# Opening of a projection stage: token transposes by chunk into eight PSUM banks, first weight slot split over three engines

### What does this kernel compute?

```python
D_MODEL = 1024; N_META = 16; SEQ = 256; DEC_BATCH = 8; DEC_SEQ = 4    # 272 + 32 = 304 tokens
CONV_CH = 3072                                                        # 24 blocks of 128 columns

def rmsnorm(x, w):
    x32 = x.astype(F32)
    y = x32 * lax.rsqrt(jnp.mean(x32 * x32, axis=-1, keepdims=True) + EPS)
    return (y * w.astype(F32)).astype(x.dtype)

# mixer(rmsnorm(x, norm_mix[l]), ...):
    p = jnp.einsum('btd,dc->btc', h, w_in).astype(F32)
    qkv, z, b_a, a_a, q_b, k_b, v_b, r_b, lr, g_a, g_b = split_cols(p)
    xc = jnp.concatenate([conv_buf.astype(F32), qkv], axis=1)
    conv = cw[0] * xc[:, 0:T]
    for i in range(1, CONV_W):
        conv = conv + cw[i] * xc[:, i:i + T]
    qkv = jax.nn.silu(conv)
```

### What does the change do?

The transposes run chunk by chunk: all eight pieces of chunk 0, then of chunk 1, then of chunk 2, into eight PSUM banks, with three filler matmuls behind each of the first two chunks. `xT_done` is signalled once, at the end. The rounding of the first weight slot is split: ScalarE rounds the first half between its second and third eviction, GpSimd rounds and subtracts the second half in the middle of its masks, and VectorE subtracts the first half behind its fifth piece. `first_block` waits for each half where it needs it, and the 24 transposes of the convolution history move from ahead of block 0 to its inside, before piece 5.

```diff
--- before.py
+++ after.py
@@ -279,16 +279,22 @@
             ins = self.nc.tensor.matmul(self.psum[b][:, 0:NT], lo[:, j, c], xh(j), start=False, stop=(j == KB - 1))
         ins.then_inc(self.unit_done, 1)
 
-    def first_block(self, pe, HI, arriving):
+    def first_block(self, pe, HI, arriving, halves, between):
 
         h, lo = (w.rearrange("p (j c) -> p j c", j=KB) for w in (HI[0], self.LOW[:, 0, :]))
         pe.wait_ge(self.w_hi, 1)
         for j in range(KB):
+            if j == KB // 2:
+                pe.wait_ge(halves["hi_b"], 1)
+            if j == 5:
+                between()
             pe.wait_ge(arriving, j + 1)
             self.nc.tensor.matmul(self.psum[0][:, 0:NT], h[:, j, 0:128], self.hH[:, j, :], start=(j == 0), stop=False)
             self.nc.tensor.matmul(self.psum[0][:, 0:NT], h[:, j, 0:128], self.hL[:, j, :], start=False, stop=False)
         pe.wait_ge(self.w_lo, 1)
         for j in range(KB):
+            if j == KB // 2:
+                pe.wait_ge(halves["lo_b"], 1)
             ins = self.nc.tensor.matmul(self.psum[0][:, 0:NT], lo[:, j, 0:128], self.hH[:, j, :], start=False, stop=(j == KB - 1))
         ins.then_inc(self.unit_done, 1)
 
@@ -298,7 +304,7 @@
 STORED_DELTA = 16 * (2 + HA + 1)
 STORED_GLA = STORED_DELTA + 16 * 5
 A1 = 8576
-WARM = 24
+WARM, BRIDGE = 24, 3
 
 
 def front(k):
@@ -329,14 +335,14 @@
     WSH, WSL = k.carve_r(23728, KB * 48, KB, 48), k.carve_r(24112, KB * 48, KB, 48)
     ROW = k.carve(24496, 256, 16, 16)
     SPREAD = k.carve(21376, 2048, 16, 128)
+    HALF = SW // 2
     RS = k.carve(14136, NT)
     HIST = [k.psum[4][:, 24 * b:24 * b + 24] if b < 21 else k.psum[3][:, 304 + 24 * (b - 21):328 + 24 * (b - 21)] for b in range(NCB)]
     s = named(nc, "front", """x0_in x1_in x2_in nm_in ws_in par_in late_in sc_in ident_ready mask_ready row_ready spread_ready rstd_ready xn_ready xT_done hH_ready xT_evac
         wsh_ready ws_ready small_done smT_ready small_ready
         hist_done hist_ready conv_ready conv_silu last_ready last_done last_evac sq_ready ssum_done rs_ready rb_done
         qk_ready vT_done vT_evac kT_done kT_evac par_done par_ready g_ready gsum_done gsum_ready lr_done lr_ready
-        act_c dve_c pool_c""")
-    TB = (1, 2, 6, 7)
+        hi_b lo_b act_c dve_c pool_c""")
     ctx = ExitStack()
     block = ctx.enter_context(nc.Block())
 
@@ -405,6 +411,10 @@
         keep(U, [[1, 128]], 0, -1)
         keep(SL, [[-1, 128]], -1, 1)
         keep(SU, [[1, 128]], -1, -1)
+        k.arrived(pl, 0)
+        nc.gpsimd.tensor_copy(HI[0][:, HALF:], k.ring[:, 0, HALF:]).then_inc(s["hi_b"], 1)
+        pl.wait_ge(s["hi_b"], 1)
+        nc.gpsimd.tensor_tensor(k.LOW[:, 0, HALF:], k.ring[:, 0, HALF:], HI[0][:, HALF:], ALU.subtract).then_inc(s["lo_b"], 1)
         blocks(BLK, 16)
         for M, m in zip(PAIR, (16, 32, 64)):
             v = M.rearrange("p (a h b) -> p a h b", h=2, b=m)
@@ -479,10 +489,12 @@
             link(nc.scalar.activation(ss[0:l, c:c + 1], ss[0:l, c:c + 1], ACT.Ln, scale=1.0 / D, bias=epsc[0:l, :]))
             nc.scalar.activation(rstd[0:l, c:c + 1], ss[0:l, c:c + 1], ACT.Exp, scale=-0.5).then_inc(s["rstd_ready"], 1)
         act.wait_ge(s["nm_in"], 16)
+        act.wait_ge(s["xT_done"], 1)
         for j in range(KB):
-            act.wait_ge(s["xT_done"], j + 1)
-            nc.scalar.activation(hH[:, j, :], psum[TB[j % 4]][:, 0:NT], ACT.Copy, scale=nm[:, j:j + 1]).then_inc(s["hH_ready"], 1)
-        k.high_part(act, 0, HI)
+            nc.scalar.activation(hH[:, j, :], psum[j][:, 0:NT], ACT.Copy, scale=nm[:, j:j + 1]).then_inc(s["hH_ready"], 1)
+            if j == 1:
+                k.arrived(act, 0)
+                nc.scalar.activation(HI[0][:, 0:HALF], k.ring[:, 0, 0:HALF], ACT.Copy).then_inc(k.w_hi, 1)
         act.wait_ge(s["ws_in"], 48)
         nc.scalar.activation(WSH, wsm, ACT.Copy).then_inc(s["wsh_ready"], 1)
         k.high_part(act, 1, HI)
@@ -607,9 +619,11 @@
                                     rstd[0:l, c:c + 1], None, ALU.mult).then_inc(s["xn_ready"], 1)
         for j in range(KB):
             dve.wait_ge(s["hH_ready"], j + 1)
-            nc.vector.scalar_tensor_tensor(hL[:, j, :], psum[TB[j % 4]][:, 0:NT], nm[:, j:j + 1], hH[:, j, :],
+            nc.vector.scalar_tensor_tensor(hL[:, j, :], psum[j][:, 0:NT], nm[:, j:j + 1], hH[:, j, :],
                                            ALU.mult, ALU.subtract).then_inc(s["xT_evac"], 1)
-        k.low_part(dve, nc.vector, 0, HI)
+            if j == 4:
+                dve.wait_ge(k.w_hi, 1)
+                nc.vector.tensor_tensor(k.LOW[:, 0, 0:HALF], k.ring[:, 0, 0:HALF], HI[0][:, 0:HALF], ALU.subtract).then_inc(k.w_lo, 1)
         dve.wait_ge(s["wsh_ready"], 1)
         nc.vector.tensor_tensor(WSL, wsm, WSH, ALU.subtract).then_inc(s["ws_ready"], 1)
         k.low_part(dve, nc.vector, 1, HI)
@@ -693,19 +707,20 @@
         pe.wait_ge(s["ident_ready"], 1)
         for _ in range(WARM):
             mm(psum[0][:, 0:128], ident, ident, start=True, stop=True)
-        for j in range(KB):
-            if j >= 4:
-                pe.wait_ge(s["xT_evac"], j - 3)
-            for c in range(3):
-                if j == 0:
-                    pe.wait_ge(s["xn_ready"], c + 1)
-                ins = tr(psum[TB[j % 4]][:, T0[c]:T0[c] + L[c]], XN[0:L[c], c, 128 * j:128 * j + 128], L[c])
-            ins.then_inc(s["xT_done"], 1)
-        pe.wait_ge(s["sc_in"], 16)
-        for b in range(NCB):
-            ins = tr(HIST[b], SC[0:24, 128 * b:128 * b + 128], 24)
-        ins.then_inc(s["hist_done"], 1)
-
+        for c in range(3):
+            pe.wait_ge(s["xn_ready"], c + 1)
+            for j in range(KB):
+                ins = tr(psum[j][:, T0[c]:T0[c] + L[c]], XN[0:L[c], c, 128 * j:128 * j + 128], L[c])
+            for _ in range(BRIDGE if c < 2 else 0):
+                mm(psum[0][:, NT:NT + 128], ident, ident, start=True, stop=True)
+        ins.then_inc(s["xT_done"], 1)
+
+        def histories():
+
+            pe.wait_ge(s["sc_in"], 16)
+            for b in range(NCB):
+                ins = tr(HIST[b], SC[0:24, 128 * b:128 * b + 128], 24)
+            ins.then_inc(s["hist_done"], 1)
         def parameters():
 
             pe.wait_ge(s["xT_evac"], KB)
@@ -770,7 +785,7 @@
             if b >= 3:
                 pe.wait_ge(s["hist_ready"], b - 2)
             if b == 0:
-                k.first_block(pe, HI, s["xT_evac"])
+                k.first_block(pe, HI, s["xT_evac"], s, histories)
             else:
                 k.block_of_slot(pe, b // 2, b % 2, b % 3, HI)
             if b == 0:
```

### What did one profiled run look like?

One profiled execution on the slowest core, in us unless ns is written; L12 is line 12 of the kernel. 1 busy time (PEld: TensorE's weight loads), 2 busy tenths in 40 slices (PEclk: granted clock), 3 DMA queues, 4 the chain that ended last, 5 costly groups with the idle time before them and its releaser, 6 DMA issues. The chain is left out here.

```text
span 920.2 us, 16205 instructions
## 1 busy us (share of the span) xinstructions
PE 859.5 (93%) x6828; PEld 715.1 (78%) x6828; DVE 407.1 (44%) x690; ACT 303.4 (33%) x604; POOL 211.0 (23%) x242
## 2 busy tenths in 40 slices
PE   8999988989799989999899999997999999999984
PEld 6988877979786979865699999997996566666451
DVE  4688874444423533154485422672341232232223
ACT  6585555323134137333264444233101001010003
POOL 8611316656120101101242007755000000000000
PEclk7999999999966889999799999999989999999997
DMA  8934106100001369601494545440579999999991
GB/s 225 308 97 136 47 1 169 30 1 2 1 7 47 92 208 306 197 10 47 165 307 143 180 140 181 138 143 41 184 315 368 421 420 420 422 420 421 420 397 56
DMA packets 98021, 175.51 MB, mean 191 GB/s; under 512 B 9076, under 2 KB 84436, under 8 KB 85605
## 3 DMA queue, kind: packets, MB, share of 16 engines
q1 hardware_dynamic: 97944, 174.42, 53.0%
HBM read 163.13 MB, written 10.95 MB: 189 GB/s over the span
## 5 line engine op out<-in xcount | busy, mean ns | idle before, releaser
L277 PE MATMUL ps<-rounded,rounded 128*128 128x304 f32 x632 | 198.0, 313 | 4.1 <-PEq L1320 1.6
L279 PE MATMUL ps<-rounded,rounded 128*128 128x304 f32 x632 | 193.4, 306 | 0.0
L278 PE MATMUL ps<-hL,rounded 128*128 128x304 f32 x504 | 154.8, 307 | 0.0
L277 PEld LDWEIGHTS ps<-rounded,rounded 128*128 128x128 f32 x632 | 121.6, 192 | 17.2 <-issue 13.1
L279 PEld LDWEIGHTS ps<-rounded,rounded 128*128 128x128 f32 x632 | 121.8, 193 | 0.0
L265 POOL TENSOR_TENSOR rounded<-ring,rounded 128x2048 fp32r<-128x2048 f32 x16 | 73.4, 4586 | 198.7 <-ACT rounded L259 143.6
L265 DVE TENSOR_TENSOR rounded<-ring,rounded 128x2048 fp32r<-128x2048 f32 x32 | 74.7, 2333 | 59.6 <-ACT rounded L259 59.3
L278 PEld LDWEIGHTS ps<-hL,rounded 128*128 128x128 f32 x504 | 97.8, 194 | 0.1
L259 ACT ACTIVATE rounded<-ring 128x2048 fp32r<-128x2048 f32 x48 | 91.4, 1909 | 18.4 <-PE ps L279 16.2
L1131 PE MATMUL ps<-arena 128*128 128x128 f32 (+1 forms) x576 | 64.7, 277 | 1.5 <-DVE arena L1036 1.1
L1131 PEld LDWEIGHTS ps<-arena 128*128 128x128 f32 (+1 forms) x576 | 62.2, 192 | 3.1 <-DVE arena L1036 1.8
(11 more groups left out here) (404 smaller groups left out, 1546.5 us busy)
## 6 DMA issues: line engine op xcount, KB each, us to landing
ring<-in_w_in SPq DMA_DIRECT2D x36, 1024.0 KB, 8.2
ring<-in_expert_w_gate SPq DMA_DIRECT2D x16, 1024.0 KB, 20.9
ring<-in_expert_w_up SPq DMA_DIRECT2D x16, 1024.0 KB, 15.9
ring<-in_expert_w_down SPq DMA_DIRECT2D x16, 1024.0 KB, 23.9
arena<-in_expert_w_down SPq DMA_DIRECT2D x12, 1024.0 KB, 21.2
arena<-in_expert_w_gate SPq DMA_DIRECT2D x12, 1024.0 KB, 21.4
arena<-in_expert_w_up SPq DMA_DIRECT2D x12, 1024.0 KB, 24.3
ring<-in_w_proj_a SPq DMA_DIRECT2D x4, 1024.0 KB, 5.1
```

Of the source, the lines that this page charges most:

```text
L277: self.nc.tensor.matmul(self.psum[b][:, 0:NT], h[:, j, c], xh(j), start=(j == 0), stop=False)
L278: self.nc.tensor.matmul(self.psum[b][:, 0:NT], h[:, j, c], xl(j), start=False, stop=False)
L279: ins = self.nc.tensor.matmul(self.psum[b][:, 0:NT], lo[:, j, c], xh(j), start=False, stop=(j == KB - 1))
```

### What were the times without the change?

| what | value |
|---|---|
| time, median of 3 runs (lowest, highest) | 918.2 us (916.18, 928.0) |
| span of the profiled execution | 920.2 us |
| busy share of the span | PE 93%, VectorE 44%, ScalarE 33%, GpSimd 23% |
| warm-up matmuls of TensorE | 2.69 to 9.90 us |
| first normalized chunk ready, third ready | 8.5 us, 12.0 us |
| token transposes, first start to last end | 9.73 to 17.9 us |
| ScalarE's eviction, VectorE's subtraction, of one piece | 0.51 us, 0.53 us |
| block 0 on TensorE | 20.82 to 26.99 us |
| spacing of 304-column matmuls in block 0, in the small projections | 0.25 us, 0.14 us |
| GpSimd's subtraction of a whole slot (128 x 2048), mean | 4.59 us |
| GpSimd's last-row copy of block 3 | 44.68 us |

### Did it help?

Run time went up by 0.68%.

The changed kernel takes 927.8 us (median of 15 runs, 920.4 to 936.0) against 920.4 us for the kernel before (15 runs, 916.2 to 929.1). The ratio is 1.0068, with a 95% interval of 1.0038 to 1.0098: slower by 0.7%, where 0.3% faster was forecast. (Disturbed executions are left out of every ratio and of the times of the first stage alone; medians and ranges of the whole kernel name all.)

A forecast was written before the change was run, and what follows sets the result against it. The norm's ScalarE and VectorE chain bounds up to 12 us, then TensorE at the lower clock. Block 0 2.2 us earlier (4.8 at full clock), less 0.5 for GpSimd, was put at about 2.5: 918.2 to 915.7 us, range 912 to 919.5.

The forecast's parts named there:

- GpSimd term: GpSimd's masks end some 4.6 us later, at 42.2 us; ScalarE may wait in block 3: half a microsecond lost.
- the shift goes through: Behind block 0: ScalarE and VectorE start per-block work with its end, so the 2.2 us gain carries on.
- The opening itself: Up to block 0's end: transposes end near 13.8 us, block 0 starts at 16.1, ends near 24.8, 2.2 us earlier.
- The sum: Whole kernel: about 2.5 us earlier, from 918.2 to 915.7 us, after half a microsecond taken off.
- the case at full clock: Block 0 with TensorE at the full clock: ends near 22.2 us, 4.8 us earlier.
- the named way to the other side: Small projections: clock falls later, 24 matmuls cost 2.7 us more; with GpSimd's lateness 919.5 us; no separate chance given.
- The base: Opening of the kernel before, from its trace: block 0 ends at 27.0 us, lower clock up to about 26.6.

The follow-up runs named there:

- the repeated comparison: The changed kernel measured once more, nothing further changed, against the kernel before: ratio 1.0071 (1.0037 to 1.0105).

### Why was the prediction wrong?

The prediction was a time of 915.7 us, 2.5 us faster: block 0 of the projection ends 2.2 us earlier, that shift goes through to the end, and half a microsecond is lost to GpSimd's later masks. Measured: slower by 0.7%, about 6 us. The step that failed is the middle one with its GpSimd term, "the shift goes through, less half a microsecond".

**The main cause that the runs show is GpSimd: 1.6 us of the loss by the clearest comparison, and about half of it by the ratios.** The change gives GpSimd half of the first weight slot ahead of its masks. Behind the masks stand its copies of each block's last rows, and ScalarE needs the first of these before it can reuse a buffer when it takes the result of block 3. That first copy moves from 37.8 to 44.4 us. With GpSimd's part given back the whole kernel's ratio to the kernel before fell from 1.0071 to 1.0035 (0.9995 to 1.0075), which halves it but isn't clear of either value. Compared at the same mean clock (an estimate by a straight line of time against mean granted clock), the changed kernel was 2.9 us slower than before and without GpSimd's part 1.3 us; the difference of 1.6 us is clear of noise (about 0.5 to 2.7). The stage that was changed, run alone, takes 149.9 us against 146.4 before, and some 2.3 us of that remain at the same mean clock.

The traces show how it works. In five of them without GpSimd's part ScalarE takes the result of block 23 at 96.2 us after block 1 starts, whatever the opening did. In six with it that distance is 96.2 to 101.6 us, longest where block 1 starts earliest. With the filler matmuls taken out of the changed stage, block 1 starts at 26.9 us and block 23 comes at 125.9 us, exactly where it comes with a block 1 at 29.7 us, and 1.3 us behind an unchanged stage whose block 1 started at 28.45. Five of the six have block 23 at 82.1 to 82.4 us behind GpSimd's first copy. With TensorE's idle gap filled too and the opening at full clock, the wait for GpSimd was 4.95 us and the stage took 152.5 us. So the changed stage cannot turn a faster opening into time. In the traces of the changed kernel itself, whose block 1 starts at 29.7 to 30.05 us, the wait costs only 0 to 0.5 us; that it costs more in executions with an earlier block 1 is argued from the other traces and not seen in a trace of this kernel.

**Step by step.**

- *The opening itself: right.* Transposes over near 13.8 us (14.1), block 0 begun at 16.1 (16.09), histories hidden. Block 0 ended at 25.4 us where 24.8 was forecast and 27.0 had been measured, so it won 1.6 of the 2.2 us, at the lower clock.
- *The sum: not made from its terms.* 2.2 us less half a microsecond is 1.7 us. The 2.5 us hold some weight on the case at full clock (4.8 us), which the prediction doesn't state and which no trace of the changed kernel shows.
- *"So the shift goes through": wrong.* In the pair of traces block 1 starts only 0.65 us earlier, and block 23 comes only 0.1 us earlier. The first part went because the lower clock reached into the small projections, up to 27.5 us. That was the named way to the other side (2.7 us; the trace shows about 1). It isn't what sets the changed stage's time: with the fillers out the lower clock was over by 23 us, with the gap filled there was none in the opening, and the stage still took 149.8 and 152.5 us beside 149.9.
- *GpSimd: mis-sized, and the step that failed with it.* Its masks were to end at 42.2 us and to cost half a microsecond. They ended at 44.23 us. The sum took two halves of at most 2.3 us (measured 1.04 and 2.35) and left out that GpSimd, which runs its program in order, would stand idle for 3.73 us until the weights had landed. Half a microsecond is what the traced execution lost. But the cost isn't fixed: of ScalarE's wait about 1 us is won back by slack behind, and all above it is paid. In the traced changed kernel a wait of 1.5 us cost 0.5; behind an earlier block 1 a wait of 3.9 us cost 2.8.
- *The base: one trace.* The forecast took block 1 at 30.70 us as the kernel's own. Two other executions of the unchanged opening had it at 28.98 and 28.45 us, since the clock came back earlier; three traces of the changed opening have 29.71 to 30.05. The traced execution was a poor one, and the 2.2 us of block 0 were measured against it. Over these few traces the changed opening isn't ahead at block 1 at all.

The Trainium skill ("TensorE: Matmul & The Clock Gate", Part 1) says that the gate's observation runs free of the kernel's start, so the transition point varies. The traces agree that it varies: the same unchanged opening had its clock back at 23.2 us in one execution and at 26.5 in another. The Trainium skill ("GPSIMD Engine Reference", section 3.1) puts a two-input operation on GpSimd at about twice VectorE's time; here the subtraction of a half slot took 2.35 us on GpSimd and 1.22 on VectorE.

**What stays open.** The stage alone accounts for some 3.5 us of about 6 (3.4 to 9.7 by the interval of the repeated comparison). Its pair of traces is 2.9 us apart, and in that pair GpSimd's wait costs nothing up to block 23: 1.3 us come from a later block 1 and 1.6 us from behind block 23, in a stretch at the lower clock near 133 us. That stretch stands in both traces of the full kernels too, so it may be chance that the stage before alone has none; the runs don't settle how often it comes in either kernel. The stage alone with GpSimd's part given back wasn't timed, so GpSimd's share of the 3.5 us isn't measured.

Without GpSimd's part 1.3 us remain at the same mean clock, and no run says what they are. And 2.7 of the 5.6 us by which the repeated kernel was slower go with a mean granted clock that is lower by 0.003. Where it is made, and why these stretches should be more frequent or costlier after the change, isn't settled. A mere later beginning of the stages behind doesn't show as the reason: 2.3 us of idle time put between the stages made the kernel 2.3 us slower, but with an interval from 1.3 us faster to 5.9 us slower.

### What carries over to other kernels?

An engine with low busy share is not free if it has a queue of later work that others wait for. Before it is given more, look for the first thing behind it that another engine needs, add the idle time of its new wait to its work, and compare that with the time of need in a fast execution, not a mean one. A gain upstream of such a point vanishes: look at the two landmarks around it, here block 1 and block 23, and at whether their distance stays. Where the clock's stretches vary by execution, one trace isn't a base for a 2 us gain: time the stage alone, and compare executions of the same mean granted clock. And add a forecast up from its terms, so that a sum of 1.7 us doesn't become 2.5.

### What did the runs show of the hardware?

Keeping TensorE busy went along with a later lower clock, or none, but it bought less than thought. With the idle gap from 13.9 to 15.9 us filled, the clock stayed at 2.4 GHz through the opening and block 0 ended at 22.9 instead of 25.3 us. Then TensorE was idle for 3.8 us between 42 and 50 us, behind the wait for GpSimd, and a stretch at 1.2 GHz followed, from about 49.3 to 52.6 us by the clock of these two stretches:

```profile
46.00:50.00 4.00, 1.40 (x5) 0.90 (x6) 1.73 (x4) 3.84 (x10) 0.33 (x2) 0.91 0.85 264
50.00:54.00 4.00, 4.00 (x22) 4.00 (x21) 3.93 (x5) 3.42 (x8) 2.25 (x2) 0.67 0.02 4
```

That is the order in one trace; without fillers TensorE was idle for 2.75 us between 40 and 50 us and the clock stayed at 2.4 GHz.

The time of one and the same kernel follows its mean granted clock: in 25 executions of the kernel before, the mean clock ran from 0.937 to 0.955 and the time from 927 to 914 us, about 0.8 us for each 0.001.
